# The prompt's attention and the samples' attention in one interleaved stage

## The edit

The two functions become one stage with one program for each engine. A slot b of 9 holds the prompt's steps 2b and 2b+1, the products and sums of the keys of sample b, and the softmax and values of sample b-1; the second half of a sample's value products comes in the slot after. The products on constants are left out. The queries are replicated ahead of slot 0, the results of samples 0 to 6 are gathered in the last slot ahead of the last values. Loops over samples are unrolled on TensorE, ScalarE and VectorE. To fit both in one stage, the score tiles are packed in three banks of PSUM, several small products share a bank, and two SBUF buffers (`A`, `rows`) lie in parts of `proj`.

```diff
-def attend_prompt(nc, ins, c, proj, v_tok, oT, past, rows_out):
...
+def attend(nc, ins, c, proj, v_tok, oT, past, vnew, rows_out):
...
     with Stage(nc, "att") as s:
...
         dist = s.sb("dist", [P, WM])
         S = [[s.sb(f"S{b}{e}", [P, WM]) for e in range(2)] for b in range(2)]
-        A = s.sb("A", [P, WM])
+        A = proj[:, 8, 0:WM]
...
+        Q = s.sb("Q", [P, DEC, 512])
...
+        rows = proj[0:HC, 12:14, :].rearrange("p m t -> p (m t)")[:, 0:PAST + 1]
...
+        orow = Q[0:HA, :, :]
+        pS = s.ps("pS", [P, 3 * 512])
+        pT = s.ps("pT", [P, 4, P])
+        pO = s.ps("pO", [P, 4, P])
+        pR = s.ps("pR", [P, PAST])
+        pC = s.ps("pC", [P, 512])
+        pQ = [pR[:, b * 512:(b + 1) * 512] for b in range(2)]
+        pA = pC[:, 0:NPAGE * HA].rearrange("p (g h) -> p g h", h=HA)
+        pA1 = pC[0:1, NPAGE * HA:NPAGE * HA + HA]
+        pV = pC[0:HA, :]
+        pN = pC[0:HC, 0:DEC]
+        pG = pT[:, 0, 0:HA * DEC]
...
-        ptab, fetched = s.sem("ptab"), s.sem("fetched")
...
-            sp.dma_start(past["pages"][:, :], ins["page_table"].rearrange("b n -> (b n)").unsqueeze(0)).then_inc(ptab, 16)
+            sp.dma_start(pages[:, :], ins["page_table"].rearrange("b n -> (b n)").unsqueeze(0)).then_inc(ptab, 16)
             sp.wait_ge(ptab, 16)
             for b in range(2):
-                load_pages(sp, past["ck"], past["pages"], b * NPAGE, past["K"][b], fetched)
-            sp.wait_ge(fetched, 16 * 2 * NPAGE)
+                load_pages(sp, past["ck"], pages, b * NPAGE, K[b], kin[b])
+            with sp.Fori(1, DEC // 2) as i:
+                for b in range(2):
+                    sp.wait_ge(kfree[b], i)
+                    load_pages(sp, past["ck"], pages, i * (2 * NPAGE) + b * NPAGE, K[b], kin[b])
...
+            chain = Chain(pool, pstep)
...
+            pool.wait_ge(ptab, 16)
+            pool.wait_ge(rows_out, 16 * 4)
+            with pool.Fori(0, DEC // 2) as i:
+                for b in range(2):
+                    pool.wait_ge(vfree[b], i + 1)
+                    load_pages(pool, past["cv"], pages, i * (2 * NPAGE) + b * NPAGE, V[b], vin[b])
+                    pool.dma_start(vn[b][:, :], vnew[bass.ds(i * 2 + b, 1), :]).then_inc(vin[b], 16)
...
         @blk.tensor
         def _(pe):
             def scores(n):
+                if n >= N:
+                    return
                 h, i = steps[n]
-                for e in range(2):
-                    q = slice(64 * e, 64 * e + 64)
-                    if n:
-                        pe.wait_ge(biased, 2 * (n - 1) + e + 1)
-                    x0 = PAD + META + i * P
-                    for a, b in ((0, min(width(i), 512)), (512, width(i))):
-                        if b > a:
-                            last = nc.tensor.matmul(pS[e][:, a:b], proj[q, h, x0:x0 + P], proj[q, 4 + h, PAD + a:PAD + b],
-                                                    start=True, stop=True)
-                    last.then_inc(scored, 1)
-
-            def keep_busy(count):
-
-                for k in range(count):
-                    nc.tensor.matmul(idle[:, 0:P], c["ident"][:, :], c["ones"][:, :], start=True, stop=True)
-
-            scores(0)
-            scores(1)
-            for n, (h, i) in enumerate(steps):
-                if n + 2 < len(steps):
-                    scores(n + 2)
-                keep_busy(3 if n else 16)
+                w, x0 = width(i), PAD + META + i * P
+                over = max(0, w - 512)
+                key = lambda e, a, b: (proj[64 * e:64 * e + 64, h, x0:x0 + P], proj[64 * e:64 * e + 64, 4 + h, PAD + a:PAD + b])
+
+                def product(e, a, b):
+                    l, r = key(e, a, b)
+                    return nc.tensor.matmul(score_columns(i, e)[:, a:b], l, r, start=True, stop=True)
+
+                if n:
+                    pe.wait_ge(biased, 2 * n - (0 if over else 1))
+                last = product(0, 0, w - over)
+                if over:
+                    product(0, w - over, w).then_inc(ends, 1)
+                    pe.wait_ge(ends, n // 4 + 1)
+                    last = product(1, 0, over)
+                last.then_inc(scored, 1)
+                if n:
+                    pe.wait_ge(biased, 2 * n)
+                product(1, over, w).then_inc(scored, 1)
+
+            def replicate(b):
+                if b >= 2:
+                    pe.wait_ge(qcop, b - 1)
+                for h in range(HA):
+                    q = proj[:, h, zs + b:zs + b + 1].to_broadcast([P, P])
+                    last = nc.tensor.matmul(pQ[b % 2][:, h * P:(h + 1) * P], q, c["ident"][:, :], start=True, stop=True)
+                last.then_inc(qrep, 1)
+
+            def transposed(n):
+                if n >= N:
+                    return
+                h, i = steps[n]
                 pe.wait_ge(mixed, n + 1)
-                for j, w in blocks(i):
-                    last = nc.tensor.transpose(pT[0:w, j, :], A[:, j * P:j * P + w], c["ident"][:, :])
-                last.then_inc(turned, 1)
-                pe.wait_ge(copied, n + 1)
                 if n:
                     pe.wait_ge(taken, n)
                 for j, w in blocks(i):
-                    last = nc.tensor.matmul(pO[:, 0:P], v_tok[0:w, j, h * DV:(h + 1) * DV], AT[0:w, j, :],
+                    last = nc.tensor.transpose(turned_to(j)[0:w, :], A[:, j * P:j * P + w], c["ident"][:, :])
+                last.then_inc(turned, 1)
+
+            def mixed_values(n):
+                if n >= N:
+                    return
+                h, i = steps[n]
+                pe.wait_ge(copied, n + 1)
+                for j, w in blocks(i):
+                    last = nc.tensor.matmul(pO[:, 0, :], v_tok[0:w, j, h * DV:(h + 1) * DV], AT[0:w, j, :],
                                             start=(j == 0), stop=(j == i + 1))
                 last.then_inc(summed, 1)
+
+            def turn(b):
+                if 0 <= b < DEC:
+                    pe.wait_ge(sdone, b + 1)
+                    pe.wait_ge(qcop, DEC)
+                    if b:
+                        pe.wait_ge(laid, 2 * b)
+                    for pg in range(NPAGE):
+                        last = nc.tensor.transpose(pR[0:HC, pg * P:(pg + 1) * P], Sc[:, pg, :, :].rearrange("p e h -> p (e h)"),
+                                                   c["ident"][:, :])
+                    last.then_inc(dturned, 1)
+
+            def combine(b):
+                if 0 <= b < DEC:
+                    pe.wait_ge(combd, b + 1)
+                    pe.wait_ge(newc, 1)
+                    if b:
+                        pe.wait_ge(kept, b)
+                    for pg in range(NPAGE):
+                        nc.tensor.matmul(pA[:, pg, :], rows[:, pg * P:(pg + 1) * P], comb[:, :], start=True, stop=True)
+                    nc.tensor.matmul(pA1, rows[:, PAST:PAST + 1], comb[:, :], start=True, stop=True).then_inc(backt, 1)
+
+            def values(b, lo, hi):
+                if 0 <= b < DEC:
+                    if lo == 0:
+                        pe.wait_ge(bcop, b + 1)
+                        pe.wait_ge(vin[b % 2], (b // 2 + 1) * (16 * (NPAGE + 1)))
+                    for pg in range(lo, hi):
+                        nc.tensor.matmul(pV, at[:, pg, :], V[b % 2][:, pg, :], start=(pg == 0), stop=False)
+                    if hi == NPAGE:
+                        nc.tensor.matmul(pV, atn[:, :], vn[b % 2][:, :], start=False, stop=True).then_inc(dsummed, 1)
+
+            def gather(b):
+                for h in range(HA):
+                    last = nc.tensor.matmul(pG[:, h * DEC + b:h * DEC + b + 1], orow[:, b, h * DV:(h + 1) * DV],
+                                            c["ident"][0:HA, h:h + 1], start=True, stop=True)
+                return last
+
+            for b in range(2):
+                pe.sem_inc(vfree[b], 1)
...
+            scores(0)
+            replicate(0)
+            replicate(1)
+            scores(1)
+            for b in range(2, DEC):
+                replicate(b)
+            pe.wait_ge(prods, 1)
+            for b in range(DEC):
+                last = nc.tensor.matmul(pN[:, b:b + 1], qk[:, b, :, :].rearrange("p e h -> p (e h)"), c["ones"][:, 0:1],
+                                        start=True, stop=True)
+            last.then_inc(newd, 1)
+            for b in range(DEC + 1):
+                turn(b - 1)
+                values(b - 2, NPAGE // 2, NPAGE)
+                scores(2 * b + 2)
+                transposed(2 * b)
+                mixed_values(2 * b)
+                scores(2 * b + 3)
+                transposed(2 * b + 1)
+                combine(b - 1)
+                mixed_values(2 * b + 1)
+                if b == DEC:
+                    for d in range(DEC - 1):
+                        gather(d)
+                values(b - 1, 0, NPAGE // 2)
+            values(DEC - 1, NPAGE // 2, NPAGE)
+            pe.wait_ge(kept, DEC)
+            gather(DEC - 1).then_inc(gathered, 1)
...
+            def keep_query(b):
```

(265 more changed lines are left out.)

50 lines of the change are left out of this document (6 added, 44 removed).

## What the kernel has to compute

```python
def diff_attn_prompt(q, k, v, lam):            # blocks of 128 queries
...
        s = jnp.einsum('bqhcd,bkhcd->bhcqk', qb, kp).astype(F32) * (DA_DK ** -0.5)
        dist = (qpos[:, None] - kpos[None, :]).astype(F32)
        s = jnp.where(dist >= 0, s - slopes * dist, -jnp.inf)
        pr = jax.nn.softmax(s, axis=-1)
        att = pr[:, :, 0] - lam * pr[:, :, 1]
        return jnp.einsum('bhqk,bkhv->bqhv', att.astype(vp.dtype), vp)
...
def diff_attn_sample(q, k, v, lam, k_past, v_past):
...
    s_past = jnp.einsum('bqhcd,bkhcd->bhcqk', q, k_past).astype(F32) * scale
    s_past = s_past - slopes * d_past
    s_new = jnp.einsum('bqhcd,bkhcd->bhcqk', q, k).astype(F32) * scale
...
    pr = jax.nn.softmax(jnp.concatenate([s_past, s_new], axis=-1), axis=-1)
    att = (pr[:, :, 0] - lam * pr[:, :, 1]).astype(v.dtype)
    return (jnp.einsum('bhqk,bkhv->bqhv', att[..., :P], v_past)
            + jnp.einsum('bhqk,bkhv->bqhv', att[..., P:], v))
```

## Baseline

| | us |
|---|---|
| median of 3 runs | 2489.42 (2484.75 to 2493.2) |
| the profiled execution: its time, its span | 2488.63, 2487.3 |
| PE (TensorE matmul) busy | 2253.2 (91%) |
| DVE (VectorE) busy | 1647.8 (66%) |
| ACT (ScalarE) busy | 782.3 (31%) |

### One profiled run, no edit

The page is one execution under the profiler, slowest core; times in us unless marked ns, Lnnn a source line. Parts: engine busy times, 40 slices in busy tenths (PEclk is TensorE's granted clock), DMA queues, the critical chain, the costliest instruction groups (busy, mean ns, idle before and its releaser), DMA issues. The chain is left out here.

```text
span 2487.3 us, 44282 instructions
## 1 busy us (share of the span) xinstructions
PE 2253.2 (91%) x16758; PEld 1996.8 (80%) x16758; DVE 1647.8 (66%) x3387; ACT 782.3 (31%) x1390; POOL 836.6 (34%) x686
## 2 busy tenths in 40 slices
PE   2999898898699887999899969999999899999998
PEld 1999897775534786776588769999999899999997
DVE  2672474545683634997099637877777688888885
ACT  1422232213322210112277533333333233333321
POOL 2000000000121000323000046677777667777762
PEclk9999899888788898999999979999999999999999
DMA  2223001212284312213229977887888678888871
GB/s 73 69 78 124 32 5 37 75 53 86 84 288 144 123 41 79 71 61 120 88 79 232 234 280 283 306 340 288 304 301 309 248 264 302 331 339 306 330 283 35
DMA packets 256772, 442.91 MB, mean 178 GB/s; under 512 B 81552, under 2 KB 182347, under 8 KB 241900
## 3 DMA queue, kind: packets, MB, share of 16 engines
q1 hardware_dynamic: 206444, 261.58, 32.6%
q0 software_dynamic: 50176, 179.28, 19.0%
HBM read 398.50 MB, written 42.30 MB: 177 GB/s over the span
## 5 line engine op out<-in xcount | busy, mean ns | idle before, releaser
L2691 POOL TENSOR_TENSOR experts_VL<-experts_V,experts_VH 128x2048 fp32r<-128x2048 f32 x64 | 297.5, 4648 | 226.5 <-ACT experts_VH L2617 226.2
L2568 PE MATMUL experts_pV<-experts_GH,experts_VH 128*128 128x376 f32 x1024 | 360.4, 352 | 9.5 <-DVE keep_xT L2736 8.6
L2568 PE MATMUL experts_pV<-experts_GH,experts_VL 128*128 128x376 f32 x1024 | 344.0, 336 | 0.0
L2568 PE MATMUL experts_pV<-experts_GL,experts_VH 128*128 128x376 f32 x1024 | 342.9, 335 | 0.0
L2736 DVE TENSOR_TENSOR keep_xT<-experts_pV,keep_xT 128x376 f32<-128x376 f32 x512 | 273.0, 543 | 71.0 <-PE experts_pV L2568 70.8
L2555 PE MATMUL experts_pH<-keep_xl,experts_UH 128*128 128x376 f32 x704 | 236.6, 336 | 0.0
L2555 PE MATMUL experts_pH<-keep_xh,experts_UL 128*128 128x376 f32 x704 | 236.5, 336 | 0.0
L2555 PE MATMUL experts_pH<-keep_xh,experts_UH 128*128 128x376 f32 x704 | 236.2, 335 | 0.0
L2568 PEld LDWEIGHTS experts_pV<-experts_GH,experts_VH 128*128 128x128 f32 x1024 | 195.1, 191 | 15.4 <-DVE keep_xT L2736 15.2
L2611 ACT ACTIVATE experts_UH<-experts_pU 128x512 fp32r<-128x512 f32 x176 | 105.3, 598 | 324.4 <-PE experts_pU L2543 324.4
L2568 PEld LDWEIGHTS experts_pV<-experts_GL,experts_VH 128*128 128x128 f32 x1024 | 195.2, 191 | 0.0
(11 more groups left out here) (470 smaller groups left out, 5186.6 us busy)
## 6 DMA issues: line engine op xcount, KB each, us to landing
experts_V<-in_peer_v SPq DMA_DIRECT2D x64, 1024.0 KB, 6.3
experts_U<-in_peer_u SPq DMA_DIRECT2D x44, 1024.0 KB, 8.8
experts_M<-scratch_gates SPq DMA_DIRECT2D x64, 344.0 KB, 3.0
keep_K<-in_cache_k SPq DMA_DIRECT2D x64, 256.0 KB, 3.5
keep_V<-in_cache_v POOLq DMA_DIRECT2D x64, 256.0 KB, 3.8
front_w<-in_w_in SPq DMA_DIRECT2D x30, 512.0 KB, 3.9
scratch_gates<-spread_M SPq DMA_DIRECT2D x2, 7680.0 KB, 36.7
pick_U<-in_peer_u SPq DMA_DIRECT2D x24, 512.0 KB, 3.7
```

Of the source, the lines that this page charges most:

```text
L2568: last = nc.tensor.matmul(bank(q, n)[:, 0:DT], l, r, start=(t == 0), stop=(t == 5))
L2691: nc.gpsimd.tensor_tensor(VL[q.b][:, :, :], V[q.b][:, :, :], VH[q.b][:, :, :].bitcast(F32), ALU.subtract).then_inc(v_lo, 1)
```

## Forecast, written ahead of the run

VectorE and TensorE were taken as nearly level, TensorE a little ahead, at 19.2 us a slot. Set-up 13, slot 0 16, seven slots 134 and last slot 27 make 190 us in place of 215, 25 less: 2464 us, range 2449 to 2481.

## Measured

Slower: a run takes 0.62% more time than it did.

The merged stage takes 2502.41 us (median of 20 runs, 2498.31 to 2508.79); the kernel before took 2484.73 us in the same session (20 runs). The ratio is 1.0062, with an interval from 1.0051 to 1.0074: slower by 17.7 us from median to median (15 us by the ratio), where 25 us less were forecast. It lies in the changed stage: in the two profiles that lasts, from VectorE's first operation to the copy of the samples' result, 235.7 us (575.4 to 811.1) against 217.8 us (579.4 to 797.2), which is 17.9 us. The rest of the span was 6.7 us shorter in the second profile, which is within the spread of runs of one kernel (2481.71 to 2501.34 us for the kernel before).

What follows compares the result with a forecast made beforehand.

Steps and rivals of the forecast that it cites:

- the 19.9 us of idle products: TensorE in the stretch from 582.15 to 797.20 us: removing these products was counted as 19.9 us saved.
- TensorE's other durations: TensorE's work in the changed stretch without idle products, query replication and gathering: 139.8 us, 17.5 us a slot.
- Slots 1 to 7: Seven slots of the merged stage at 19.2 us each, 134 us in all.
- The last slot: End of the merged stage: about 27 us, one sample's chain running alone plus seven eighths of the gathering.
- The set-up: Ahead of slot 0, counted from 582.15 us: about 13 us for the replication and the first keys.
- Slot 0: First slot of the merged stage, which has no softmax: 16 us.
- The stretch that changes: The change acts on 215.05 us of the span, from 582.15 to 797.20 us.
- VectorE's work in it: VectorE's work in the changed stretch: 133.6 us, 16.7 us for each of eight slots.
- the transfers: Page transfers, which kept the DMA engines 0.81 busy before, get longer slots and should no longer hold anything up.
- The strongest contrary way: In-order queues wait at every hand-over: slots of 23.5 us, stage 220.5 us, about 2498 us; chance of slower 0.05.

Runs made afterwards that it cites:

- the best run: Merged stage with five idle products a slot and the widest step cut from 528 to 512 positions: 2476.28 us, ratio 0.9959 to the kernel before.

## Afterwards

### Why the prediction was wrong

**The main cause.** Leaving out the idle products on TensorE let its granted clock fall from 2.4 to 1.2 GHz for a large part of the stage, and at that clock TensorE's work sets the length of a slot. The merged stage made the kernel 15 to 18 us slower (2502.41 us), and no other share of that loss that a run shows is as large. Two runs show it from both sides. With the idle products alone taken out of the two-stage kernel, nothing merged, it took 2499.51 against 2486.95 us (ratio 1.0055): the clock in the prompt's attention went from 0.93 to 0.50, and that part from 67.7 to 79.1 us. With five idle products a slot put back into the merged stage, where TensorE waits, and a batch of 24 while it waited for the first keys, it took 2484.52 us (ratio 0.9982), where the merged stage alone had a ratio of 1.0062; one slot then held the full clock and took 18.2 us in place of 23.8. The Trainium skill, page "TensorE: Matmul & The Clock Gate", section "What's actually happening", says it in one sentence: "the default state is throttled, and activity releases the throttle." The traces agree in part: the clock fell where the idle products were left out, but from 692 to 700 us of the merged stage it stayed at 0.50 although TensorE was busy for 7.9 of 8.0 us.

**The step that failed.** The prediction counted the 19.9 us of idle products as work saved, and took TensorE's other durations over from a profile in which those products kept the clock up: 139.8 us for eight slots (139.7 by the rows), 17.5 us each. Measured were 113.3 us of TensorE work in slots 2 to 6, 22.7 us each, at a mean clock of 0.73. The sum went wrong in three terms. Slots 1 to 7 took 158 us, where seven of 19.2 us (134 us) were forecast. The last slot took 42 us, where 27 were forecast: TensorE came to it some 6 us behind with the values of the prompt's last step and the sample before, and did the turning back, the gathering and half of the last values at 0.50 (0.63 over the last 26 us). Held against the same products in the two-stage kernel, the clock cost some 6 us there by my estimate (3.57 us for 1.94, 12.1 for 9.6, 9.3 for 7.0), and ScalarE's exponential came 2.6 us late, behind the copy of the sample before. The set-up took 19.2 us from VectorE's first operation, where 15.7 were forecast (13 from 582.15 us, and 2.7 us before that); VectorE waited 8.0 us of it for the first keys. Slot 0, forecast at 16 us, took 16.5 us.

**What was right.** The stretch that changes, and VectorE's work in it: 16 to 17.3 us a slot in slots 1 to 6, forecast 16.7. A slot of 19.2 us can be had: with five idle products in it one slot at the full clock took 18.2 us, and two took 17.9 us in the best run, all three slots with the narrower score products. That the transfers would stop holding things up was right too, apart from the first keys: VectorE waited for those ahead of slot 0 and for none later.

**The strongest contrary way.** The prediction told it as slots of 23.5 us, from engines that wait for each other at every hand-over, and 2498 us. These numbers came close by luck, for the reason was mostly another: in slots 2 to 6 TensorE was busy for 113.3 of 119.0 us. With the prompt's scores moved ahead of the sample's work in TensorE's queue, VectorE's waits for scores fell from 31.5 to 3.1 us, and the kernel still took 2494.74 us (ratio 1.0023): those for TensorE's transposes and for ScalarE's exponential had grown by 11.0 and 9.6 us. The order alone is worth 8 to 10 us of the loss, where the idle products brought 18 to 20 us. The two were not tried together, so how far these shares overlap is open.

**A second cost that was not forecast.** To fit both halves in PSUM, the two score tiles were packed in three banks, and in the widest steps the kernel makes the second product of the pair wait for the first. One behind the other the pair took 4.86 us, mostly at the lowered clock, and 2.65 us at the full clock (in the run with the most idle products); side by side, in the two-stage kernel, 2.33 and 1.26 us. With these steps cut from 528 to 512 positions, so that each product has its own bank and 16 keys of four steps are left out, the kernel took 2491.22 us (ratio 1.0023 where it had 1.0062). The Trainium skill, page "TensorEngine Tiling (Array Packing)", section "Gotcha 1: PSUM Pressure", warns that row tiles of the array cannot use one bank of PSUM at the same time. The traces fit that, 1.29 us for the pair in separate banks, but no run let both products into one bank without the kernel's own wait.

**Where the gain of merging went.** A part of it shows with both remedies: with the idle products and the pair side by side the kernel took 2476.28 us, ratio 0.9959 (0.9941 to 0.9977) to the kernel before, and the stage 208.7 us in place of 217.8. That is some 9 of the 25 us that were forecast, and in a kernel that leaves out the scores of 16 keys in four steps; with the idle products alone no gain shows (ratio 0.9982, 0.9962 to 1.0001). The last slot (39.1 us where 27 were forecast), the set-up (20.2 where 15.7 were) and slot 2 (22.9 where 19.2 were) hold the rest and more, for the other slots together were shorter than forecast. What exactly makes the clock fall in one slot and not in the next stays open: no run varied it alone.

### What to carry to other kernels

Before you count a filler product, or any work on TensorE, as saved time, read the granted clock of the stretch and ask what keeps it up; durations read at 2.4 GHz hold only as long as that stays (the same pair of score products took 1.26 us and, at 1.2 GHz, 2.33 us). When stages are merged, look at the clock inside one period of the new loop, not at the busy share: here TensorE was 95% busy in slots 2 to 6 (113.3 of 119.0 us) at a mean clock of 0.73. And when buffers are packed to make room, see which products ran side by side only because they had banks of their own.

### What the runs showed that was not expected

TensorE's clock stayed low while its records were full: from 696 to 700 us in the merged stage it was busy for 4.00 of 4.00 us at 0.50, in products with eight rows of weights and four moving columns. In the two-stage kernel it even fell in such a stretch, at about 789 us, among the 64 products with one moving column that gather the samples' results, with TensorE busy from 786 us on. The busy share did not tell the clock here.

Of the two amounts of idle products tried, the smaller was the better. Some 26.5 us of them in the stage brought 18 us, 47.9 us of them brought hardly anything that the medians show (ratios 0.9982 and 1.0057, where the merged stage alone has 1.0062), at nearly the same clock of 0.88 and 0.90 in slots 2 to 6. With 26.5 us the queue had hardly a wait left (0.9 us in slots 2 to 6), and of what more of them cost the clock gave back only a part.
